# Attention steps taken in couples in a fused transformer layer

## The edit

Two steps form a couple. TensorE has for each couple: the transposes of both steps of the couple before, in a row; the first scores; six projections; the second scores; six projections; the weighing of both steps of the couple before; six projections (the first couple of a pair begins with its scores and a run). The transposed weights of the two steps lie side by side in banks 5 to 7, the scores in banks 3 and 4 instead of 4 and 5, the outputs of both steps in bank 2, the V transposes in bank 4. Waits that were counted by step are counted by couple (`couple_end`). ScalarE's and VectorE's lists are written anew, with the halves of the projections (`take_half`) and the cuts of the weights (`cut_hi_after`, `cut_lo_after`) at other places. The work of each engine stays the same. Of the three loops over couples in the diff the first is ScalarE's, the second VectorE's, the third TensorE's.

```diff
         def o_bank(b, rows, part):
-            return ps[rows, 2 + b % 2, part * P:(part + 1) * P]
+            first = (2 * (b % 2) + part) * P
+            return ps[rows, 2, first:first + P]
...
+        def couple_end(b):
+            return b // 2 * 2 + 2
+
+        def probs_t(b, n):
+            first = 5 * HALF + b % 2 * KEYS
+            return ps[:, :, :].rearrange("p b n -> p (b n)")[:, first:first + n]
...
+            for u in range(COUPLES + 1):
+                a = 2 * u
+                pair, i = divmod(u, PER_PAIR)
+                if u >= 1:
+                    take_pt_hi(a - 2)
                     take_pt_hi(a - 1)
+                if u < COUPLES:
+                    exponentials(a)
+                    if i == 1:
+                        take_v(pair, 1)
+                    if half_at(u, HALF_ROUNDED[0]):
+                        take_half(*half_at(u, HALF_ROUNDED[0]))
+                    scale_probs(a)
+                    exponentials(a + 1)
+                    if half_at(u, HALF_ROUNDED[1]):
+                        take_half(*half_at(u, HALF_ROUNDED[1]))
+                    if i == 6:
+                        cut_hi_after(pair + 1, 3)
+                    scale_probs(a + 1)
+                    if i == 0:
+                        take_v(pair, 0)
+                if u >= 1:
+                    take_low(a - 2)
+                    take_low(a - 1)
+                if half_at(u, HALF_ROUNDED[2]):
+                    take_half(*half_at(u, HALF_ROUNDED[2]))
+                if i == 3:
+                    cut_hi_after(pair + 1, 1)
+                elif i == 0 and u > 0:
+                    cut_hi_after(pair, 5)
...
+            for u in range(COUPLES + 2):
+                a = 2 * u
+                pair, i = divmod(u, PER_PAIR)
+                if u < COUPLES:
                     add_scores(a)
...
+                if 1 <= u <= COUPLES:
+                    take_pt_lo(a - 2)
                     take_pt_lo(a - 1)
+                if u < COUPLES:
+                    invert_sum(a)
+                    add_scores(a + 1)
+                    if half_at(u, HALF_RESTS[0]):
+                        take_half_lo(*half_at(u, HALF_RESTS[0]))
+                    if i == 1:
+                        take_v_lo(pair, 1)
+                    invert_sum(a + 1)
+                    if i == 0:
+                        take_v_lo(pair, 0)
+                if 1 <= u <= COUPLES:
+                    add_o(a - 2)
+                    add_o(a - 1)
+                if half_at(u, HALF_RESTS[1]):
+                    take_half_lo(*half_at(u, HALF_RESTS[1]))
+                if u in (1, 2):
+                    pool_half(1, u - 1)
+                if u == 0:
                     cut_lo_after(0, 5)
+                elif i == 1 and u > 1:
+                    cut_lo_after(pair, 5)
+                elif u < COUPLES and i in (4, 6):
+                    cut_lo_after(pair + 1, i - 3)
...
+            for u in range(COUPLES):
+                a = 2 * u
+                pair, i = divmod(u, PER_PAIR)
+                if i == 0:
                     scores(a)
+                    run(u, 0)
+                if u >= 1:
+                    transpose_probs(a - 2)
                     transpose_probs(a - 1)
+                if i < 2:
+                    transpose_v(pair, i)
+                if i > 0:
+                    scores(a)
+                    run(u, 0)
+                scores(a + 1)
+                run(u, 1)
+                if i == 0:
+                    run(u, 2)
+                if u >= 1:
                     weigh(a - 2)
+                    weigh(a - 1)
+                if i > 0:
+                    run(u, 2)
```

More of the change, by code:

```diff
@@ L56 @@
 PROJ = 3 * 2 * KT * 3
-PER_STEP = PROJ // STEPS
 EARLY = N_BRANCH
@@ L447, in score_cols @@
             if width_of(t) <= HALF:
-                return ps[:, 4, 0:width_of(t)]
-            return ps[:, 4:6, 0:KEYS // 2]
+                return ps[:, 3, 0:width_of(t)]
+            return ps[:, 3:5, 0:KEYS // 2]
         def like_scores(ap, t):
@@ L912, in _, with half_at @@
                 add_bias(t)
[L915 to L923, removed]
-            return None
[L926 to L933, removed]
+        N_STEPS = PAIRS * STEPS
+        COUPLES = N_STEPS // 2
+        PER_PAIR = STEPS // 2
+        HALF_ROUNDED = ({4: (2, 0)}, {1: (0, 0), 3: (1, 1), 4: (2, 1), 5: (3, 0)},
+                        {1: (0, 1), 2: (1, 0), 5: (3, 1), 6: (4, 0), 7: (5, 0)})
+        HALF_RESTS = ({2: (0, 1), 3: (1, 0), 4: (2, 0), 6: (3, 1)}, {1: (0, 0), 3: (1, 1), 4: (2, 1), 5: (3, 0)})
+        def half_at(u, table):
+            pair, i = divmod(u, PER_PAIR)
+            if u < COUPLES and i in table and not (pair == PAIRS - 1 and table[i][1] == 1):
+                return pair + 1, *table[i]
+            return None
+        def couple_end(b):
[3 more added lines that the diff above has]
+            return ps[:, :, :].rearrange("p b n -> p (b n)")[:, first:first + n]
         @block.scalar
@@ L1084, in take_v @@
                 copy(v_high(pair % 2, slice(4 * half, 4 * half + 4)),
-                     ps[:, 5, :].rearrange("p (t c d) -> p t c d", t=4, d=HEAD_DIM)).then_inc(vt_hi, 1)
+                     ps[:, 4, :].rearrange("p (t c d) -> p t c d", t=4, d=HEAD_DIM)).then_inc(vt_hi, 1)
             for r in range(6):
@@ L1101, in take_low @@
                 pair, h, t = step_of(b)
-                act.wait_ge(pv_done, b + 1)
+                act.wait_ge(pv_done, couple_end(b))
                 if b == STEPS:
@@ L1109, in take_pt_hi @@
                 nb = blocks_of(step_of(b)[2])
-                act.wait_ge(pt_done, b + 1)
+                act.wait_ge(pt_done, couple_end(b))
                 if b >= 2:
                     act.wait_ge(pv_done, b - 1)
-                copy(pt[:, b % 2, 0:nb, 0, :], banks(6)[:, 0:nb * P].rearrange("p (b q) -> p b q", q=P))\
+                copy(pt[:, b % 2, 0:nb, 0, :], probs_t(b, nb * P).rearrange("p (b q) -> p b q", q=P))\
                     .then_inc(pt_hi_done, 1)
[L1116 to L1126, removed]
-                    take_pt_hi(a - 1)
[L1128 to L1137, removed]
@@ new lines, in exponentials, with scale_probs @@
+            def exponentials(a):
+                col, w = a % STAT_COLS, width_of(step_of(a)[2])
+                act.wait_ge(biased, a + 1)
+                nc.scalar.activation(probs[a % 2][:, 0:w], probs[a % 2][:, 0:w], ACT.Exp,
+                                     bias=neg_max[:, col:col + 1], scale=-1.0,
+                                     accum_out=row_sum[:, col:col + 1]).then_inc(exp_done, 1)
+            def scale_probs(a):
+                col, w = a % STAT_COLS, width_of(step_of(a)[2])
+                act.wait_ge(inv_done, a + 1)
+                copy(probs[a % 2][:, 0:w], probs[a % 2][:, 0:w], scale=inv_sum[:, col:col + 1]).then_inc(probs_done, 1)
@@ L1645, in take_v_lo @@
                 s, ts = pair % 2, slice(4 * half, 4 * half + 4)
-                nc.vector.tensor_tensor(v_low(s, ts), ps[:, 5, :].rearrange("p (t c d) -> p t c d", t=4, d=HEAD_DIM),
+                nc.vector.tensor_tensor(v_low(s, ts), ps[:, 4, :].rearrange("p (t c d) -> p t c d", t=4, d=HEAD_DIM),
                                         f(v_high(s, ts)), ALU.subtract).then_inc(vt_free, 1)
@@ L1699, in take_pt_lo, with invert_sum @@
                 nb = blocks_of(step_of(b)[2])
-                dve.wait_ge(pt_hi_done, b + 1)
+                dve.wait_ge(pt_hi_done, couple_end(b))
                 nc.vector.tensor_tensor(pt[:, b % 2, 0:nb, 1, :],
-                                        banks(6)[:, 0:nb * P].rearrange("p (b q) -> p b q", q=P),
+                                        probs_t(b, nb * P).rearrange("p (b q) -> p b q", q=P),
                                         f(pt[:, b % 2, 0:nb, 0, :]), ALU.subtract).then_inc(pt_lo_done, 1)
-            for a in range(N_STEPS + 3):
-                pair, h, t = step_of(a)
-                if a < N_STEPS:
+            def invert_sum(a):
+                col = a % STAT_COLS
+                dve.wait_ge(exp_done, a + 1)
+                nc.vector.reciprocal(inv_sum[:, col:col + 1], row_sum[:, col:col + 1]).then_inc(inv_done, 1)
@@ L1719, in _ @@
-                if a >= 3:
-                    add_o(a - 3)
-                if 1 <= a <= N_STEPS:
-                    take_pt_lo(a - 1)
-                if a < N_STEPS and h == 0 and t < 2:
-                    take_v_lo(pair, t)
-                if a == 0:
+                if 1 <= u <= COUPLES:
+                    take_pt_lo(a - 2)
+                    take_pt_lo(a - 1)
+                if u < COUPLES:
[8 more added lines that the diff above has]
+                        take_v_lo(pair, 0)
@@ L1726, in _ @@
+                if 1 <= u <= COUPLES:
[6 more added lines that the diff above has]
+                if u == 0:
                     cut_lo_after(0, 5)
-                elif cut_of(a - 1):
-                    cut_lo_after(*cut_of(a - 1))
```

(55 more changed lines are left out.)

## The program it belongs to

```python
q = q.reshape(B, nc, CHUNK, N_HEADS, HEAD_DIM) * (HEAD_DIM ** -0.5)
...
s = jnp.einsum('bnqhd,bnkhd->bnhqk', q, kb).astype(jnp.float32)
...
s = jnp.where(valid, s + bias[None, None], NEG_INF)
p = jax.nn.softmax(s, axis=-1).astype(vb.dtype)
o = jnp.einsum('bnhqk,bnkhd->bnqhd', p, vb)
```

## Baseline

| what | before |
|---|---|
| median of 3 runs | 1402.79 us (1402.46 to 1402.83) |
| profiled execution | 1402.69 us |
| its span in the trace | 1400.9 us |
| TensorE busy | 1380.7 us (99%) |
| VectorE busy | 982.4 us (70%) |
| ScalarE busy | 652.7 us (47%) |
| GpSimd busy | 429.3 us (31%) |
| TensorE in the chain that ended last | 90% |
| mean granted TensorE clock | 0.999 |

### Its profile

The page is one execution under the profiler, slowest core; times in us unless marked ns, Lnnn a source line. Parts: engine busy times, 40 slices in busy tenths (PEclk is TensorE's granted clock), DMA queues, the critical chain, the costliest instruction groups (busy, mean ns, idle before and its releaser), DMA issues.

```text
span 1400.9 us, 17410 instructions
## 1 busy us (share of the span) xinstructions
PE 1380.7 (99%) x6560; PEld 1151.1 (82%) x6560; DVE 982.4 (70%) x1356; ACT 652.7 (47%) x925; POOL 429.3 (31%) x454
## 2 busy tenths in 40 slices
PE   6999999999999999999999999999999999999997
PEld 4888888888888888888888888888888888888886
DVE  7899777776499935564588797655656736447688
ACT  7523777877522133112436754444334635343251
POOL 1023655656565000000035236334344200001225
PEclk9999999999999999999999999999999999999999
DMA  9985466474665234653702645443446978466371
GB/s 344 330 277 151 137 188 172 155 198 152 205 193 173 91 105 131 219 161 120 262 8 114 217 144 195 158 156 131 150 158 224 310 265 286 171 224 239 102 228 77
DMA packets 159083, 256.42 MB, mean 183 GB/s; under 512 B 11352, under 2 KB 81422, under 8 KB 159000
## 3 DMA queue, kind: packets, MB, share of 16 engines
q1 hardware_dynamic: 144152, 204.97, 44.0%
q0 software_dynamic: 14848, 50.34, 10.8%
HBM read 182.36 MB, written 68.71 MB: 179 GB/s over the span
## 4 chain that ended last, share of the span: by engine, by line
PE 90%; DVE 5%; ACT 2%; SPq 1%; issue 1%; DMA 1%; DVEq 0%; ACTq 0%
PE ps L2181 23%; PE ps L2182 23%; PE ps L2183 23%; PE ps L2347 12%; PE ps L2387 2%; PE ps L2412 2%; PE ps L2397 2%; DVE bn L1426 1%; DVE mid L1877 1%; DMA ada<-in_w_ada_dram 1%; PE ps L2288 1%; PE ps L2282 1%; PE ps L2283 1%; DVE mix_tmp L1870 1%; ACT mix_tmp L961 1%
## 5 line engine op out<-in xcount | busy, mean ns | idle before, releaser
L2001 DVE TENSOR_TENSOR part_lo<-k_raw,part_hi 128x1024 fp32r<-128x1024 f32 x112 | 147.1, 1343 | 56.8 <-ACT part_hi L938 53.8
L2182 PE MATMUL ps<-part_lo,part_hi 128*128 128x512 f32 (+1 forms) x460 | 176.4, 383 | 0.0
L2183 PE MATMUL ps<-part_hi,part_lo 128*128 128x512 f32 (+1 forms) x460 | 176.4, 383 | 0.0
L2181 PE MATMUL ps<-part_hi 128*128 128x512 f32 (+1 forms) x460 | 176.4, 383 | 0.0
L2181 PE MATMUL ps<-act_hi,w_hi 128*128 128x512 f32 (+1 forms) x448 | 171.6, 383 | 0.0
L2183 PE MATMUL ps<-act_hi,w_lo 128*128 128x512 f32 (+1 forms) x448 | 170.9, 382 | 0.0
L2182 PE MATMUL ps<-act_lo,w_hi 128*128 128x512 f32 (+1 forms) x448 | 170.9, 382 | 0.0
L938 ACT ACTIVATE part_hi<-k_raw 128x1024 fp32r<-128x1024 f32 x112 | 116.4, 1059 | 111.8 <-DMA k_raw<-tw_scratch 50.2
L1420 DVE TENSOR_TENSOR w_lo<-w_raw,w_hi 128x1024 fp32r<-128x1024 f32 x51 | 67.3, 1320 | 54.6 <-ACT w_hi L938 54.6
L2181 PEld LDWEIGHTS ps<-part_hi 128*128 128x128 f32 x460 | 86.4, 188 | 17.2
L2183 PEld LDWEIGHTS ps<-part_hi,part_lo 128*128 128x128 f32 x460 | 86.4, 188 | 17.0
(11 more groups left out here) (294 smaller groups left out, 3279.2 us busy)
## 6 DMA issues: line engine op xcount, KB each, us to landing
k_raw<-h_scratch SPq DMA_DIRECT2D x112, 256.0 KB, 4.5
w_raw<-in_w_in_dram SPq DMA_DIRECT2D x41, 512.0 KB, 4.1
ada<-in_w_ada_dram SPq DMA_DIRECT2D x8, 2048.0 KB, 10.9
tw_rows<-in_w_ff_dram POOLq DMA_DIRECT2D x64, 256.0 KB, 4.1
tw_scratch<-tw_sum POOLq DMA_DIRECT2D x32, 512.0 KB, 3.5
h_scratch<-h_sum POOLq DMA_DIRECT2D x64, 256.0 KB, 2.9
k_raw<-tw_scratch SPq DMA_DIRECT2D x64, 256.0 KB, 5.4
pair_raw<-in_w_ff_dram SPq DMA_DIRECT2D x13, 1024.0 KB, 6.3
```

The costliest lines, as they stand in the source:

```text
L2001: nc.vector.tensor_tensor(part_lo[s][:, :, :], k_raw[rs][:, :, :], f(part_hi[s][:, :, :]), ALU.subtract)\
L2181: nc.tensor.matmul(out, sh, mh, start=first, stop=False)
L2182: nc.tensor.matmul(out, sh, ml, start=False, stop=False)
L2183: return nc.tensor.matmul(out, sl, mh, start=False, stop=last)
```

## A guess before measuring

The prediction took TensorE to bound the attention stage. Its terms, -3 - 2 + 11 = +6 us, were shaded to +4.5, giving 1407.3 us, range 1398 to 1413.

## Timing with the edit

Slower: a run takes 1.2% more time than it did.

| what | before | after |
|---|---|---|
| median | 1402.62 us (4 runs) | 1419.74 us (1419.20 to 1420.13, 4 runs) |
| ratio, 95% interval | | 1.0121 (1.0108 to 1.0134) |
| first scores to first pooling matmul | 139.59 to 371.89 = 232.3 us | 139.42 to 388.43 = 249.0 us |
| rest of the span behind it | 1029.0 us | 1029.0 us |

The change makes the kernel 17.1 us slower, and 16.7 of it lie inside the attention stage; what follows takes as long as before. (The stage is read from the start of the first `scores` matmul to that of `w_pool_bd`.)

What follows compares the result with a forecast made beforehand.

Steps and rivals of the forecast that it cites:

- TensorE bounds the stage: Attention stage, about 143 to 366 us: TensorE has hardly a wait, so the time is the spacing of matmul starts.
- Plus 11 us at eleven cuts: Weight-tile remainders (1.42 us) right before VectorE reads the scores: VectorE 1.3 us late, TensorE stands about 1 us, 11 times.
- The count of places: Where TensorE would stand for a late VectorE: 11 places, in three couples of each pair of heads, all at cuts.
- Minus 3 us for fewer switches from transposes: TensorE, fp32 transposes back to a projection: 32 of 64 switches removed, about 0.1 us each, 3 us less.
- Minus 2 us for waits of the old order: Attention stage: short waits of the old order, 2 us at most, may go too.
- Minus 1.5 us because a stall also gives VectorE time: Sum of +6 us shaded to +4.5, since a TensorE stall also gives VectorE its time back.
- The way to the other side: VectorE's idle time suffices before the scores come, cuts cost nothing, 3 to 5 us saved: 1398.5 us; chance of faster 0.30.

## Looking back

### Why the prediction was wrong

The prediction was 1407.3 us with a range up to 1413; measured were 1419.7.

**The main cause: VectorE reaches the scores late, by the order of its own list.** Six projections (1.4 us) between the two scores of a couple leave VectorE some 0.3 us of room (an estimate: its reading takes 0.82 + 0.08 us, behind some 0.2 us until the scores are there), and the list puts its filler work (cuts of weights, rests of halves, pooling) behind output additions that wait for ScalarE's last copies. VectorE stands 1.2 to 1.8 us before these additions in 27 of the 32 couples and then runs late; TensorE stands next. With nothing but the cuts moved ahead of the additions the kernel took 1410.5 us, and with the other fillers and the first V half moved as well 1404.6: 15.2 of the 17.1 us came back with the same work on each engine. The Trainium skill ("PSUM — Partial Sum Buffer", Engine vs sequencer instructions) says that the queues of ScalarE and VectorE are strict FIFO. The trace agrees: a hole of 1.23 us in VectorE's timeline ended at 211.6 us, with the cut of a weight whose high part was there since 206.5 us still behind in the list.

**TensorE bounds the stage.** The prediction took the stage's time as the spacing of TensorE's matmul starts, with hardly a wait. The spacing held, and the waits did not stay away: the stage grew by 16.7 us, and by the start distances TensorE's waits in it rose from 1.0 to 17.9 us. Of these, 10.4 us stand between a projection and the scores (31 places, 17.5 us against 31 x 0.23), 1.7 us are in scores that run slower after a stall (see the last section), 3.3 us stand at the V transposes, 2.1 us at the first projections of a couple, and 0.3 us are scattered.

**Plus 11 us at eleven cuts.** The prediction had TensorE stand about 1 us at each of eleven places where the cut of a weight tile comes right before the reading of the scores. Right in place and near in size: behind these cuts it stood 8.8 us, and 1.2 us more went into the slower scores, 10.0 us in all. (Its weight loads idled 11.7 us there, 0.4 to 1.5 us each.) Moving the cuts alone gave back 9.2 us.

**The count of places was the step that failed most.** I followed only the cuts. The same late VectorE also held up TensorE behind the two pooling halves, behind the rest of a half without a cut (3 places), at the first projection of a couple whose bank was not yet read (3 places), and at the second V transposes, whose bank is the first ones' (4 places). That is 7.5 us by the start distances, slower scores included, and 8.3 us of idle weight loads (2.0, 1.0, 2.0 and 3.3 us), which the sum had at nothing. Moving these other fillers and the first V half gave back another 6.0 us.

**Minus 3 us for fewer switches from transposes.** The prediction took 0.1 us off for each of 32 switches from transposes back to a projection that the merge removes. Wrong: it is zero. A projection behind transposes does take 0.085 us more (0.316 us to the next start instead of 0.23). But it also starts early: the distance behind the last transpose of a burst is 0.028 us instead of the 0.108 between two transposes. So a burst of one takes 0.03 us, of two 0.135, of three 0.25, of four 0.355, of five 0.465, of seven 0.68 and of ten 1.01, that is 0.108 us for each less some 0.075 us a burst. The matmul behind it pays back what the last transpose did not take. In the changed kernel the ten in a row take 1.01 us, where two fives took 0.93, and the lines show it:

```profile
159.05 1.25 PE L2435 MATMUL ps<-ident,probs 128*128 128x128 f32 x10
160.06 0.83 PE L2425 MATMUL ps<-kd,qs 128*128 128x320 f32 x4
160.73 0.39 PE L2382 MATMUL ps<-act_hi,w_hi 128*128 128x512 f32 x1
```

The other 0.085 us have moved to the scores, which take 0.67 us behind transposes and took 0.58 behind the weighing. So the projection term that used to follow the transposes (high x rest) looks 25 ns better for each matmul, and nothing is won: without its waits the stage takes 231.3 us before and 231.2 us after. With the two bursts put apart again, in the kernel with the moved fillers, transposes, scores and first projection of a wide couple took 1.91 us as before.

**Minus 2 us for waits of the old order.** Too much: the old order had 1.6 us of them in the list of waits and 1.0 by the start distances, and the new one has 0.8 of the same kind in the list (transposes waiting for the scaled weights) besides the new ones.

**Minus 1.5 us because a stall also gives VectorE time.** Wrong: two cuts stand two or more couples apart, and each met TensorE anew, with idle weight loads of 0.4 to 1.5 us at every one of the eleven.

**The way to the other side.** The prediction's strongest case for a faster kernel (VectorE done in its idle time, 1398.5 us) was not reached even when the fillers stood in the idle time: 1404.6. It counted on the saving of the merge, which does not exist. Whether the last 3.5 us of waits in the stage can be taken away in this order was not tried.

### What to carry to other kernels

When a buffer is released after a short run of other work instead of a whole step, ask what stands ahead of its reader in that engine's list, for every place and not only the heaviest: filler work belongs where the engine waits for someone, ahead of the instruction that waits. A matmul group with a longer mean behind another kind of work is no proof of a switch cost: take the distance over the whole burst, from the matmul before it to the second behind it. And a new issue order that takes no time from the bounding engine's own work can win only the waits that are there, here 1.0 us of the attention stage.

### What the runs showed of the hardware

Scores of four matmuls of 320 columns take 0.58 us from start to start without a wait, but 0.69 us where TensorE had stood before them, so a stall costs some 0.1 us beyond its length. Transposes cost 0.108 us each in a burst (128 columns, fp32), with 0.075 us less at the burst's end and 0.085 us more in the matmul behind it, as told above.

In the changed kernel the granted clock was 1.00 through the whole attention stage, with breaks of up to 1.1 us in TensorE's work. In the kernel with the projections dealt as 12, 3 and 3, which has some 40 us of waits there, it was not: from 296 to 299 us it was 0.50, the lower level (1.2 GHz), and from 300 us full again (2.4 GHz). TensorE had stood 1.91 us until 294.97 us (busy 7% and 3% of the two microseconds from 293 to 295 us):

```profile
294.97 0.47 PE L2382 MATMUL ps<-act_hi,w_hi 128*128 128x512 f32 x1 [1.91 <-DVE qs L1655]
...
297.03 0.63 PE L2382 MATMUL ps<-act_hi,w_hi 128*128 128x512 f32 x1
297.46 0.63 PE L2382 MATMUL ps<-act_lo,w_hi 128*128 128x512 f32 x1
...
300.53 0.39 PE L2382 MATMUL ps<-act_hi,w_hi 128*128 128x512 f32 x1
300.76 0.40 PE L2382 MATMUL ps<-act_lo,w_hi 128*128 128x512 f32 x1
```

The projections start 0.43 us apart there instead of 0.23, and I estimate from these rows that the stretch lost under 2 us. Two earlier breaks of 1.90 us in the same trace (until 160.95 and 228.16 us) left the clock at 1.00, so the length of the last break alone does not explain the fall; its cause stays open.
